# Transposed x and column vectors laid out by the host, the root as a row, and scale pieces taken in pairs

## The edit

The host hands over two more layouts: all vectors as columns of one array, and `x` with features on partitions. The kernel loads them directly, the transposed `x` ahead of all pieces, and does not load the token layout of `x` at the start any more (it is still loaded later, for the residual). ScalarE squares the transposed `x` in four quarters, VectorE folds the squares, TensorE sums them over partitions into a row that stands on all partitions, ScalarE and VectorE make the root of it, and VectorE multiplies each block's features by that row. For the blocks of 512 columns a piece holds two rows of strips; two such pieces now wait for each other and are multiplied in one go, into all four strips. The turns of `x` and of the vectors, and the moves out of PSUM behind them, are gone; three more dummy products follow the third scale piece.

```diff
 class Turn / start-up
-        t_1 = Turn(x_tok, gains, (mods, 0), x_turned, 1)
+        opening_ring, opening_hi, opening_lo = map(sem, ("opening_ring", "opening_hi", "opening_lo"))
 SyncE
-            for n, (block, p) in enumerate(PIECE_OF):
+            def load_turned_x():
+                for q in range(4):
+                    sp.dma_start(x_turned[:, 4 * q:4 * q + 4, :].rearrange("p k t -> p (k t)"),
+                                 d["x_turned"][:, 4 * q * T:4 * (q + 1) * T]).then_inc(x_turned_landed[q], 16)
+            load_turned_x()
+            for block, p in PIECE_OF:
                 opening_piece(block, p, 1)
                 opening_piece(block, p, 0)
-                if n == 0:
-                    load_x()
 GpSimd
-            for dst, src in vector_loads(d, v_rows, early=False):
-                pool.dma_start(dst, src).then_inc(late_loads, 16)
 TensorE
             def scale_piece(block, p):
-                n = FIRST_PIECE[block] + p
                 w, rows = WIDTH[block], PIECE_ROWS[block]
-                tile, slot, arrived = opening_slot(n, 1)
-                pe.wait_ge(arrived, 16 * (n // 4 + 1))
-                if p == 0 and block:
+                together = STRIPS // rows
+                if p % together < together - 1:
+                    return
+                first = p - together + 1
+                if first == 0 and block:
                     pe.wait_ge(row_out, block)
-                for k in range(rows):
-                    turn, strip = divmod(rows * p + k, STRIPS)
-                    c = DT + rows * p + k
+                for at_piece in range(first, p + 1):
+                    n = FIRST_PIECE[block] + at_piece
+                    pe.wait_ge(opening_slot(n, 1)[2], 16 * (n // 4 + 1))
+                for strip in range(STRIPS):
+                    tile, slot, _ = opening_slot(FIRST_PIECE[block] + first + strip // rows, 1)
+                    k = strip % rows
+                    c = DT + rows * first + strip
                     mm = pe.matmul(ps[strip * STRIP:(strip + 1) * STRIP, 6, 0:w],
                                    silu_c[:, c:c + 1].to_broadcast([P, STRIP]),
...
-                mm.then_inc(scale_used, 1)
+                mm.then_inc(scale_used, together)
-            def turn_x(half):
...
+            def sum_squares():
+                pe.wait_ge(xt_folded, 4)
+                for k in range(2):
+                    pe.matmul(ps[:, 3, 0:T], ones[:, :], x_squares[:, k, :], start=k == 0, stop=k == 1,
+                              skip_group_check=True)
...
             def start():
...
                 for p in range(PIECES[0]):
                     scale_piece(0, p)
-                    if p == 1:
-                        pe.wait_ge(late_loads, 16 * N_LATE)
-                        turn_vectors(range(1, V_TILES))
-                    if p == EARLY_TURNS:
-                        turn_x(0)
+                    if p == 0:
+                        sum_squares()
+                    if p == WARM_BEHIND:
+                        keep_warm(7, 3)
                 keep_warm(7, 4)
                 block_columns(0)
-                turn_x(1)
 ScalarE
             def start():
-                for dst, src in vector_loads(d, v_rows, early=True):
-                    act.dma_start(dst, src).then_inc(loads, 16)
-                act.dma_start(consts[:, :], d["consts"]).then_inc(loads, 16)
-                move_vectors([0])
+                act.dma_start(cols[:, :], d["columns"]).then_inc(cols_landed, 16)
+                act.dma_start(consts[:, :], d["consts"]).then_inc(consts_landed, 16)
...
-                turn_norm(t_1)
-                move_vectors(range(1, V_TILES))
-                park_x(0)
+                for q in range(4):
+                    act.wait_ge(x_turned_landed[q], 16)
+                    act.activation(x_squares[:, 4 * q:4 * q + 4, :], x_turned[:, 4 * q:4 * q + 4, :],
+                                   ACT.Square).then_inc(xt_squared, 1)
+                act.wait_ge(const_set, 3)
+                load_root()
+                act.wait_ge(xt_summed, 1)
+                act.activation(rstd[:, :], ps[:, 3, 0:T], ACT.Sqrt, scale=1.0 / D, bias=eps[:, :]).then_inc(xt_root, 1)
...
-                park_x(1)
 VectorE
+                fold_squares()
                 for block in range(BLOCKS + 1):
...
                         if (block, p) == (0, 1):
-                            inverse_root(x_sums, x_root[:, :], t_1.stat, t_1.squared)
...
+                            dve.wait_ge(xt_root, 1)
+                            dve.tensor_scalar(mean_x[:, :], ps[:, 3, T:T + 2], 1.0 / D, None, ALU.mult)
+                            dve.reciprocal(rstd[:, :], rstd[:, :]).then_inc(xt_root, 1)
+                            dve.wait_ge(xt_root, 2)
+                        if block < BLOCKS and p == (1 if block == 0 else 0):
+                            scale_x(block)
+            def fold_squares():
+                dve.wait_ge(xt_squared, 2)
+                dve.tensor_tensor(x_squares[:, 0:4, :], x_squares[:, 0:4, :], x_squares[:, 4:8, :],
+                                  ALU.add).then_inc(xt_folded, 1)
... two more of that size, and one of half that size
+            def scale_x(block):
+                k = slice(2 * FIRST_PAIR[block], 2 * (FIRST_PAIR[block] + PAIRS[block]))
+                root = rstd[:].rearrange("p (o t) -> p o t", o=1).to_broadcast([P, 2 * PAIRS[block], T])
+                dve.tensor_tensor(x_turned[:, k, :], x_turned[:, k, :], root, ALU.mult).then_inc(xt_scaled, 1)
 host
+def vector_columns(inputs):
...
+def turned_x(x):
+    return np.ascontiguousarray(x[0].T.reshape(DT, P, T).transpose(1, 0, 2)).reshape(P, DT * T)
```

More of the change, by code:

```diff
@@ L78 @@
 N_COLUMNS = _at
-V_TILES = -(-N_COLUMNS // P)
 C_IDENT, C_RT, C_WIN, C_FREQ, C_HEAD = 0, 128, 256, 320, 321
@@ L126 @@
 KEPT = 2
-EARLY_TURNS = 2
+WARM_BEHIND = 2
 APPLIED_BEHIND = 2
@@ L304, in build @@
         spare = place("spare", [P, 2], F32)
+        eps = place("eps", [P, 1], F32)
         square = ring[:, 0:2, :].rearrange("p k t -> p (k t)")
@@ L319, in build @@
         ident = consts[:, C_IDENT:C_IDENT + P]
-        v_rows = place("v_rows", [P, V_TILES, P], F32, big + 2 * D * 4)
-        masks_i = place("masks_i", [P, NARROW * STRIP], I32, big + (2 * D + V_TILES * P) * 4)
-        x_diag = place("x_diag", [P, 2, P], F32, big + 24 * size_tile)
+        masks_i = place("masks_i", [P, NARROW * STRIP], I32, big + 2 * D * 4)
         x_turned = place("x_turned", [P, DT, T], F32, big + 48 * size_tile)
@@ L335, in build @@
         lat = place("lat", [P, 6, 2, T], F32R, x_at)
+        x_squares = place("x_squares", [P, DT, T], F32, x_at)
         a_diag = place("a_diag", [P, HEADS, 2, P], F32, x_at)
@@ L648, in build, with __init__ @@
         class Turn:
-            def __init__(self, xh, gain, shift=None, parked=None, halves=2, of=None):
-                self.xh, self.gain, self.shift, self.parked, self.of = xh, gain, shift, parked, of
+            def __init__(self, xh, gain, shift=None, halves=2, of=None):
+                self.xh, self.gain, self.shift, self.of = xh, gain, shift, of
                 self.squared = count("x_squared", 8 if halves == 1 else 0)
                 self.stat = count("x_stat", 3 * halves)
-                self.scaled = count("xh_scaled", 0 if of is not None else 2 if halves == 1 else 8)
+                self.scaled = count("xh_scaled", 0 if of is not None else 8)
                 self.turned = count("xh_turned", DT)
@@ L699, in build @@
         dve_chain = sem("dve_chain")
-        loads = sem("loads")
-        const_set, cols_turned, cols_moved, x_parked = map(
-            sem, ("const_set", "cols_turned", "cols_moved", "x_parked"))
+        const_set, cols_landed, consts_landed, masks_landed = map(
+            sem, ("const_set", "cols_landed", "consts_landed", "masks_landed"))
+        x_turned_landed = [sem(f"x_turned_landed{q}") for q in range(4)]
+        xt_squared, xt_folded, xt_summed, xt_root, xt_scaled = map(
+            sem, ("xt_squared", "xt_folded", "xt_summed", "xt_root", "xt_scaled"))
         x_loads = sem("x_loads")
-        late_loads = sem("late_loads")
         c_sig, c_silu = map(sem, ("c_sig", "c_silu"))
@@ L810, in _ @@
         def _(pool):
-            pool.dma_start(masks_i[:, :], d["masks"]).then_inc(late_loads, 16)
-            for dst, src in vector_loads(d, v_rows, early=False):
-                pool.dma_start(dst, src).then_inc(late_loads, 16)
             pool.dma_start(pos_i[:, :], d["positions"][0:1, :].to_broadcast([P, T])).then_inc(pos_landed, 16)
+            pool.dma_start(masks_i[:, :], d["masks"]).then_inc(masks_landed, 16)
             ph = phases[0]
@@ L1066, in beside @@
                     pe.matmul(ps[:, 5, 0:T], ones[:, :], folded[:, 1, :], start=True, stop=True).then_inc(ln_mm, 1)
[L1068 to L1072, removed]
             def sum_rows(acc):
@@ L1095, in scale_piece @@
             def scale_piece(block, p):
```

(120 more changed lines are left out.)

## What the kernel has to compute

```python
cond = jax.nn.silu(c)
mod = (cond @ w_mod[layer] + b_mod[layer])          # w_mod: 2048 x 12288
shift_a, scale_a, gate_a, shift_m, scale_m, gate_m = [m[:, None, :] for m in jnp.split(mod, 6, axis=-1)]
h = _rmsnorm(x, pre_mix_g[layer]) * (1.0 + scale_a) + shift_a
proj = h @ w_in[layer]
...
x = x + gate_a * _rmsnorm(mix, post_mix_g[layer])
```

## Baseline

| what | value |
|---|---|
| median of the timed runs | 2631.47 us |
| span of the profiled execution | 2628.2 us |
| TensorE busy over the span | 2564.4 us (98%) |
| VectorE busy over the span | 1857.3 us (71%) |
| ScalarE busy over the span | 1200.9 us (46%) |
| DMA busy in the first of 40 slices (65.7 us each) | 9 tenths or more, 381 GB/s |
| mean DMA over the span | 216 GB/s |
| one VectorE subtraction of 128x1024 elements (L1905) | 1217 ns |

### Its profile

One profiled execution on the slowest core, in us unless ns is written; L12 is line 12 of the kernel. 1 busy time (PEld: TensorE's weight loads), 2 busy tenths in 40 slices (PEclk: granted clock), 3 DMA queues, 4 the chain that ended last, 5 costly groups with the idle time before them and its releaser, 6 DMA issues.

```text
span 2628.2 us, 39796 instructions
## 1 busy us (share of the span) xinstructions
PE 2564.4 (98%) x15037; PEld 2160.5 (82%) x15037; DVE 1857.3 (71%) x2312; ACT 1200.9 (46%) x1538; POOL 55.8 (2%) x83
## 2 busy tenths in 40 slices
PE   6999999989999999999999999999999999999998
PEld 4678877778888888888888888888888888888887
DVE  6778899888864466645659999896666666665444
ACT  4354644564434344444544444475544444444443
POOL 2100000020000000000010000000000000000000
PEclk9999999999999999999999999999999999999999
DMA  9988875858866666666565655566466656666664
GB/s 381 365 297 303 280 289 182 310 196 288 283 214 199 194 186 187 193 194 192 174 202 176 206 163 169 169 200 202 157 201 186 187 187 185 190 192 208 193 193 158
DMA packets 156187, 567.09 MB, mean 216 GB/s; under 512 B 17965, under 2 KB 18386, under 8 KB 155168
## 3 DMA queue, kind: packets, MB, share of 16 engines
q1 hardware_dynamic: 150912, 548.47, 63.7%
q0 software_dynamic: 4832, 16.68, 1.8%
q10 hardware_dynamic: 320, 0.25, 0.0%
HBM read 563.22 MB, written 2.11 MB: 215 GB/s over the span
## 4 chain that ended last, share of the span: by engine, by line
PE 75%; DVE 3%; issue 1%; ACT 1%; POOL 0%; DVEq 0%; ACTq 0%; POOLq 0%
PE ps L889 31%; PE ps L886 15%; PE ps L908 9%; PE ps L909 9%; PE ps L910 9%; DVE w_lo L1905 1%; DVE pr L1996 0%; PE ps L991 0%; PE ps L1017 0%; PE ps L945 0%; DVE tmp L2028 0%; DVE pr L2036 0%; PE ps L1009 0%; POOL ring L834 0%; ACT w_hi L1393 0%
## 5 line engine op out<-in xcount | busy, mean ns | idle before, releaser
L1905 DVE TENSOR_TENSOR w_lo<-w_raw,w_hi 128x1024 fp32r<-128x1024 f32 x868 | 1049.7, 1217 | 627.6 <-ACT w_hi L1390 348.0
L889 PE MATMUL ps<-acts,w_hi 128*128 128x512 f32 x4096 | 1322.8, 398 | 16.5 <-DVE w_lo L1905 7.4
L886 PEld LDWEIGHTS ps<-acts,w_lo 128*128 128x128 f32 x4096 | 770.7, 188 | 167.1 <-issue 0.5
L1393 ACT CAST w_hi<-w_raw 128x1024 fp32r<-128x1024 f32 (+1 forms) x538 | 560.5, 1047 | 618.3 <-PE ps L889 513.7
L886 PE MATMUL ps<-acts,w_lo 128*128 128x256 f32 x4096 | 829.3, 279 | 1.2 <-issue 1.2
L889 PEld LDWEIGHTS ps<-acts,w_hi 128*128 128x128 f32 x4096 | 642.2, 189 | 42.1 <-issue 18.3
L1390 ACT CAST w_hi<-w_raw 128x1024 fp32r<-128x1024 f32 x330 | 341.4, 1040 | 468.3 <-PE ps L910 388.2
L908 PE MATMUL ps<-w_hi,ff 128*128 128x512 f32 x864 | 336.4, 389 | 0.0
L910 PE MATMUL ps<-w_hi,ff 128*128 128x512 f32 x864 | 336.1, 389 | 0.0
L909 PE MATMUL ps<-w_lo,ff 128*128 128x512 f32 x864 | 336.1, 389 | 0.0
L908 PEld LDWEIGHTS ps<-w_hi,ff 128*128 128x128 f32 x864 | 162.2, 188 | 34.6 <-issue 0.8
(11 more groups left out here) (336 smaller groups left out, 1537.9 us busy)
## 6 DMA issues: line engine op xcount, KB each, us to landing
w_raw<-in_down SPq DMA_DIRECT2D x216, 512.0 KB, 4.3
w_raw<-in_gate_up SPq DMA_DIRECT2D x176, 512.0 KB, 4.2
mod_w<-in_w_mod SPq DMA_DIRECT2D x128, 512.0 KB, 6.0
w_raw<-in_up SPq DMA_DIRECT2D x128, 512.0 KB, 4.4
w_raw<-in_in_cg SPq DMA_DIRECT2D x96, 512.0 KB, 4.2
w_raw<-in_out SPq DMA_DIRECT2D x64, 512.0 KB, 4.4
w_raw<-in_in_qfb SPq DMA_DIRECT2D x48, 512.0 KB, 5.7
mod_w<-in_w_mod_first SPq DMA_DIRECT2D x32, 512.0 KB, 8.8
```

The lines of the kernel that those rows point to most:

```text
L886: mm = pe.matmul(ps[:, bank, 0:T], w_lo[:, slot, k, c:c + P], lin_.act[:, kk, 0, :], start=False, stop=at_last and n == 0, skip_group_chec ...
L889: mm = pe.matmul(ps[:, bank, :], w_hi[:, slot, k, c:c + P], lin_.act[:, kk, :, :], start=at_first, stop=at_last and n == 1, skip_group_che ...
L1393: act.copy(w_hi[:, slot, 0:kn, 0:lin_.width], w_raw[:, slot, 0:kn, 0:lin_.width]).then_inc(hi_ready, 1)
L1905: dve.tensor_tensor(low[cut], raw[cut], high[cut].bitcast(F32), ALU.subtract).then_inc(lo_ready, 1)
```

## Measured

Change in run time: +0.17%.

The changed kernel takes 2637.65 us (median of 20 runs, 2635.23 to 2639.8), the kernel before 2632.01 us beside it (20 runs, 2629.11 to 2640.1). The ratio is 1.0017, with a 95% interval of 1.0011 to 1.0023: slower, by some 4.5 us. The profiled executions differ by 5.6 us (2633.8 against 2628.2 us).

A forecast was written before the change was run, and what follows sets the result against it. TensorE was taken to bound the kernel as a whole, DMA the opening until TensorE runs behind at its end. Savings of 4.2 us (fourth block's pieces) and 2 us (first chunks, packets), 6 us off, gave 2625.5 us, between 2616 and 2633.

The forecast's parts named there:

- the opening needs the same bytes, so the DMA takes the same time: Opening, paced by DMA: same pieces, chunks and one copy of x move, so the bytes needed hardly differ; no size given.
- the paired wait that frees slots late: Opening: slots come back late; with a falling clock it costs some 7 us more than the saving, 2638 us; slower 0.13.
- its sentence on the slower side: Opening: lighter TensorE pauses more, its clock falls and slots are freed late, giving 2638 us; chance of slower 0.13.
- a clock that falls in the last 40 us of the opening: TensorE pauses more, so its clock falls there too; with late slots some 7 us over the saving; slower 0.13.
- a saving of 6 us: End of the opening and its start: 4.2 us from the fourth block's pieces plus 2 us from first chunks and packets.
- Half of the scale products, 12.6 us less TensorE work: Three blocks of 512 columns: 24 pieces at 1.05 us become 12, four strips at once, saving TensorE 12.6 us.
- Four pairs save 4.2 us at the end of the opening: Fourth block, 100 to 140 us, TensorE behind the pieces: its eight pieces save four times 1.05, 4.2 us.
- Earlier first chunks and larger packets, 2 us: Start of the opening: first chunks come earlier and packets are larger, put at 2 us saved.
- VectorE's extra work at 8 us: VectorE gets about 8 us more work, reckoned from its 1.2 us for 1024 elements.

## Looking back

### Why the prediction was wrong

The prediction was 2625.5 us (2616 to 2633), faster with a chance of 0.5. The time is 2637.65 us, slower by a ratio of 1.0017.

**The main cause.** The DMA, which paces the opening, ran out of work around 43 us. The scale pieces of `w_mod` arrive in four buffers (slots), and a slot can be filled again only when TensorE has multiplied its piece. The change joined scale pieces 2 and 3 of the second block into one product group, and left the first chunk of the projection weights where it was in TensorE's program, between the two; and it made that chunk late. So both slots were held until the chunk was done, 46.35 us instead of 37.31 us for the first, and SyncE, which issues in order, issued nothing from 38.8 us on. From 40 to 50 us the DMA moved 211 instead of 413 GB/s, and nothing from 43 to 45 us; over the first 100 us 2.3 MB were missing, which at 405 GB/s are 5.7 us, and the next phase began 5.73 us later. With one number altered, so that the pair is multiplied ahead of that chunk, the rate from 40 to 50 us was 375 GB/s and the kernel took as long as the one before (ratio 1.0002, 0.9993 to 1.0011), though the chunk was as late (39.74 us) and VectorE's new work and the load of the transposed x stayed. So the loss comes from the scale pieces that wait behind the late chunk. How much of it the joining adds is read from a trace only: with the pairs taken apart and the rest of the change kept, 2.7 us of bytes were missing instead of 5.7, but the ratio was 1.0012 (1.0003 to 1.0021), which the times do not tell from 1.0017.

**The hold alone hardly costs; the late chunk makes it cost.** The pairs alone, in the kernel before, cost nothing that the times show (1.0000, 0.9991 to 1.0009; the next phase began 1.04 us later in the trace). With the pairs and VectorE held up by two extra subtractions, so that the first chunk started at 39.97 us, that same kernel was slower by a ratio of 1.0014 (1.0005 to 1.0024). In the changed kernel the chunk is late by 2.7 us (39.80 against 37.08 us): VectorE folds squares, takes a reciprocal and scales x ahead of it, so the first chunk of weights is asked for 2.1 us later, and one more scaling of 1.22 us stands ahead of the activations. The chunk then runs 2.5 us longer, after 10.2 us in which TensorE did nothing: the granted clock from 30 to 40 us is 0.58 on the mean, and the 512-column products take 0.63 us each, the lower level of 1.2 GHz, where they took 0.39 to 0.40 us at 2.4 GHz. The Trainium skill, page "TensorE: Matmul & The Clock Gate", section "HAM oscillation — how this bites in real kernels", tells of waits for data that make the array start its next work at the lower clock; the trace agrees, with 0.79 us for the first product behind that pause against 0.50 us before. With dummy products in that pause the chunk took 2.9 us again and the DMA still did only 276 GB/s from 40 to 50 us, and the ratio was 1.0014 (1.0004 to 1.0023): the fallen clock is the smaller part of the gap.

**The step that failed: the opening needs the same bytes, so the DMA takes the same time.** The bytes were the same, but the sum took for granted that the DMA stays fed, and put the late release of slots at nothing; it measured 5.7 us. The DMA stays fed only while slots come back, and the change moved the place in the program where they do. The prediction did name the paired wait that frees slots late, in its sentence on the slower side, with 2638 us, and gave being slower 0.13. That half of the sentence is what the runs show. That its number lies within a microsecond of the time is luck: it set a cost of some 13 us, in part from a clock that falls in the last 40 us of the opening, against a saving of 6 us. The saving did not come, the granted clock was 0.91 and 1.00 in the two halves of those 40 us, and the slots were held at 39 to 46 us. What stands between the two members of a pair could have been read from the kernel's list of places (`INSIDE`) without any trace.

**Half of the scale products, 12.6 us less TensorE work: right for the single product, and worth nothing here.** Two pieces in four strips took 1.06 us where one piece in two strips took 1.05. The Trainium skill, page "TensorE: Matmul & The Clock Gate", section "Part 3: Packing small matmuls — row/col tiling", says that products in separate tiles of the array run at the same time; the trace agrees. TensorE's busy time in the first 100 us, from which the turns of x are gone as well, fell by 10.0 us (73.29 to 63.31) and turned into waits.

**Four pairs save 4.2 us at the end of the opening, where TensorE runs behind the pieces: wrong.** It was read from a busy time of 39.2 of 40 us. But TensorE waited for the fourth block's pieces before the change too (1.84 us for the last but one, at 100.83 us), and 0.91 us for the last pair after it. The lines at which VectorE makes the gains of the fourth and the fifth block, first before and then after the change:

```profile
109.92 0.16 DVE L2489 SCALAR_TENSOR_TENSOR gains<-mods,cols 128x4 f32<-128x4 f32 x1
...
128.16 0.16 DVE L2489 SCALAR_TENSOR_TENSOR gains<-mods,cols 128x2 f32<-128x2 f32 x1
```

```profile
115.04 0.17 DVE L2485 SCALAR_TENSOR_TENSOR gains<-mods,cols 128x4 f32<-128x4 f32 x1
...
133.63 0.16 DVE L2485 SCALAR_TENSOR_TENSOR gains<-mods,cols 128x2 f32<-128x2 f32 x1
```

From the one to the other it is 18.24 us before and 18.59 us after: the stretch moved as a whole, 5.1 us later, and nothing of it was saved. It even grew: from the fourth block's gains to the first issue of the next phase it is 14.98 us before (109.92 to 124.90) and 15.59 us after (115.04 to 130.63), with a new scaling of x of 0.68 us in it.

**Earlier first chunks and larger packets, 2 us: wrong in sign for the chunks.** The first chunk started 2.7 us later; no run tells what the packets gave. The prediction put VectorE's extra work at 8 us and then left it out of the sum; VectorE was busy 6.9 us more in the first 100 us (75.00 against 68.13), and part of that stands ahead of the first chunk.

**What stays open.** The changed kernel with single products moved 1.2 MB more than with pairs in the first 100 us and still ended about as late (1.0012, 1.0003 to 1.0021). In three kernels, this one among them, the granted clock from 105 to 110 us was 0.66 or 0.67, and the last scale products of the fourth block, or the chunk ahead of them, took longer there: 1.5 us longer in this kernel, and 1.5 and 2.7 us longer in two others, where a last pair took 1.93 or 1.94 us instead of 1.06. Dummy products brought the clock and the 1.5 us back in one of them, but not a time that can be told from the one without them (1.0000 against 1.0002). So this second loss is read from traces and not shown by time; the changed kernel itself does not have it. A late first chunk without pairs, in the kernel before, was not run, so the shares of the two are open.

### What to carry to other kernels

When transfers wait for slots that a consumer frees, and are issued in order, joining two consumers into one moves the release of the first slot to the second one's place in the program; look at what stands between the two, and move it behind them. Here the DMA paced the stretch, and the work taken from TensorE turned into waits, at a mean clock of 0.88 instead of 0.95 in the first 100 us. Ask instead how many microseconds of transfers are still under way when the issuing stops, and whether any release comes later than that (here the DMA stood still some 4 us after SyncE's last issue, and the release came 7.5 us after it). A new step on an engine off the critical path counts if the first chunk of the next work stands behind it.

### What the hardware showed that was not expected

A reciprocal of 256 elements per partition took VectorE 1.74 us (6.8 ns per element), while a subtraction or a product of 1024 took 1.22 us (1.2 ns per element); the root as a row on all partitions makes 256 of them where the root as a column needed 0.17 us. The length of the pause just before a chunk did not tell the clock of that chunk. After a pause of 5.1 us on TensorE the next chunk ran at the lower clock in one kernel (0.63 us for a 512-column product), and after dummy products and a pause of 2.94 us it ran at the full one in another (0.39 us). But in the kernel before, after 2.47 us of waiting at 48.85 us and one scale piece, most of a chunk ran at 0.63 us a product too, with a granted clock of 0.50 from 51 to 53 us; TensorE had been busy only 6.26 us of the 10 us from 40 to 50 us.
